# Where VectorE scales the next pair's softmax in a two-block transformer kernel: ahead of the weight splits, or at the head of its own iteration

**Trace summary.** The page is one execution under the profiler, slowest core; times in us unless marked ns, Lnnn a source line. Parts: engine busy times, 40 slices in busy tenths (PEclk is TensorE's granted clock), DMA queues, the critical chain, the costliest instruction groups (busy, mean ns, idle before and its releaser), DMA issues.

```text
span 3405.5 us, 54474 instructions
## 1 busy us (share of the span) xinstructions
PE 3267.3 (96%) x21910; PEld 3029.0 (89%) x21910; DVE 2073.3 (61%) x3174; ACT 1514.1 (44%) x2095; POOL 29.3 (1%) x44
## 2 busy tenths in 40 slices
PE   7999998999999988999888999999999999999998
PEld 7999988999999988998888988888888888888886
DVE  3458966555554456675445578867766566666666
ACT  4454444544444334434334444454444444444444
POOL 0000000000000000000000000000000000000000
PEclk9999999999999999999989999999999999999999
DMA  9335534455555533433133466656666866666663
GB/s 277 145 126 184 179 133 166 175 183 185 184 178 181 189 132 124 161 137 136 63 120 140 167 204 210 210 198 230 226 226 219 306 243 240 246 242 241 246 215 137
DMA packets 108255, 638.72 MB, mean 188 GB/s; under 512 B 11616, under 2 KB 28160, under 8 KB 38960
## 3 DMA queue, kind: packets, MB, share of 16 engines
q1 hardware_dynamic: 100368, 591.44, 48.9%
q0 software_dynamic: 7472, 44.57, 3.8%
q10 hardware_dynamic: 240, 0.25, 0.0%
HBM read 597.42 MB, written 38.80 MB: 187 GB/s over the span
## 4 chain that ended last, share of the span: by engine, by line
PE 90%; DVE 6%; ACT 2%; DMA 1%; issue 1%; DVEq 0%; ACTq 0%; SPq 0%
PE bank L358 14%; PE bank L360 14%; PE bank L375 14%; PE bank L359 14%; PE bank L376 7%; PE bank L999 7%; PE bank L997 7%; PE bank L998 7%; PE bank L966 2%; DVE wlo L343 2%; PE bank L497 1%; ACT whi L337 1%; PE bank L494 1%; DMA raw<-stream 1%; DVE dacc L1067 1%
## 5 line engine op out<-in xcount | busy, mean ns | idle before, releaser
L343 DVE TENSOR_TENSOR wlo<-raw,whi 128x1024 fp32r<-128x1024 f32 x1056 | 1287.8, 1225 | 1179.4 <-ACT whi L337 1176.5
L337 ACT CAST whi<-raw 128x1024 fp32r<-128x1024 f32 x1056 | 1104.6, 1049 | 1309.4 <-PE bank L360 782.6
L358 PE MATMUL bank<-xboth,whi 128*128 128x256 f32 x3312 | 948.9, 286 | 40.7 <-DVE xboth L1228 24.1
L359 PE MATMUL bank<-xboth,whi 128*128 128x256 f32 x3312 | 942.1, 284 | 0.0
L360 PE MATMUL bank<-xboth,wlo 128*128 128x256 f32 x3312 | 942.0, 284 | 0.0
L375 PE MATMUL bank<-xboth,whi 128*128 128x512 f32 x2048 | 727.0, 399 | 0.0
L358 PEld LDWEIGHTS bank<-xboth,whi 128*128 128x128 f32 x3312 | 641.6, 194 | 43.3 <-issue 40.5
L359 PEld LDWEIGHTS bank<-xboth,whi 128*128 128x128 f32 x3312 | 641.4, 194 | 0.7
L360 PEld LDWEIGHTS bank<-xboth,wlo 128*128 128x128 f32 x3312 | 640.7, 193 | 0.0
L376 PE MATMUL bank<-xboth,wlo 128*128 128x256 f32 x2048 | 573.1, 280 | 0.0
L375 PEld LDWEIGHTS bank<-xboth,whi 128*128 128x128 f32 x2048 | 384.7, 188 | 89.8
(11 more groups left out here) (348 smaller groups left out, 2995.8 us busy)
## 6 DMA issues: line engine op xcount, KB each, us to landing
raw<-stream SPq DMA_DIRECT2D x528, 1024.0 KB, 4.8
up_activations<-ust SPq DMA_DIRECT2D x128, 128.0 KB, 5.1
gate_matrix<-gstage POOLq DMA_DIRECT2D x8, 2048.0 KB, 14.4
gslice<-gate_matrix POOLq DMA_DIRECT2D x8, 2048.0 KB, 10.7
uin<-up_activations SPq DMA_DIRECT2D x32, 512.0 KB, 5.7
relative_band<-cband POOLq DMA_DIRECT2D x1, 3072.0 KB, 37.4
xraw<-xt SPq DMA_DIRECT2D x1, 2048.0 KB, 7.6
cbias<-relative_band POOLq DMA_DIRECT2D x1, 2048.0 KB, 20.7
```

The costliest lines, as they stand in the source:

```text
L337: nc.scalar.copy(whi[b.half][:, k, :], raw[b.raw][:, k, :]).then_inc(hi_done, 1)
L343: nc.vector.tensor_tensor(wlo[b.half][:, k, :], raw[b.raw][:, k, :], whi[b.half][:, k, :].bitcast(f32), ALU.subtract).then_inc(lo_done, 1)
L358: nc.tensor.matmul(o, whi[b.half][:, k, :], rhi[:, r, :], start=i == 0, stop=False)
L359: nc.tensor.matmul(o, whi[b.half][:, k, :], rlo[:, r, :], start=False, stop=False)
```

**Old kernel.**

| | before |
|---|---|
| median of 3 runs | 3407.22 us |
| the profiled execution, its own time | 3407.22 us |
| its span | 3405.5 us |
| TensorE matmuls busy | 3267.3 us (96%) |
| VectorE busy | 2073.3 us (61%) |
| ScalarE busy | 1514.1 us (44%) |
| mean granted TensorE clock | 0.981 |
| first attention, transposes of the probabilities (L508) | 136.6 to 251.9 us |
| second attention, the same | 1612.4 to 1726.8 us |

**Task.**

```python
# first block: sliding window, relative bias, a sink in the denominator
logits = jnp.einsum('bnqhgd,bnkhd->bnhgqk', qb, k_band).astype(jnp.float32)
logits = logits * (HEAD_DIM ** -0.5) + band_bias[None, None]
logits = jnp.where(mask[None, :, None, None], logits, jnp.float32(-1e30))
probs = jax.nn.softmax(jnp.concatenate([logits, sink], axis=-1), axis=-1)[..., :-1]
o = jnp.einsum('bnhgqk,bnkhd->bnqhgd', probs.astype(v.dtype), v_band)
...
# second block: causal, with a decay from the running sum of the forget gates
s = jnp.einsum('bqhd,bkhd->bhqk', q[:, qs:qe], k[:, :qe]).astype(jnp.float32)
s = s + cum[:, :, qs:qe, None] - cum[:, :, None, :qe]
p = jax.nn.softmax(jnp.where(mask, s, -jnp.inf), axis=-1)
outs.append(jnp.einsum('bhqk,bkhd->bqhd', p.astype(v.dtype), v[:, :qe]))
```

**Modification.** In VectorE's part of both attentions the scaling of a pair (reciprocal of the sum, and two multiplies for each head, with the sink's addition ahead in the first attention) stood in a function, called for pair 0 before the loop and for pair c+1 in iteration c right behind the maxima of pair c+1. Now it stands at the head of iteration c for pair c; the maxima of pair c+1 stay where they were. So the scaling of pair c+1 comes behind `beside(c, 0)`, the two moves of the outputs, and `beside(c, 1)`. Nothing else is changed, on VectorE or on another engine.

```diff
-            def scaled(c):
+            maxima(0)
+            for c in range(WC):
                 for par in range(2):
                     den = small[:, 8 * par + 4:8 * par + 6]
                     dve.wait_ge(sem("att_exp"), exps_before(name) + 4 * c + 2 * par + 2)
...
                     nc.vector.tensor_scalar(prob[par][:, 0, :], prob[par][:, 0, :], den[:, 0:1], None, ALU.mult)
                     nc.vector.tensor_scalar(prob[par][:, 1:3, :], prob[par][:, 1:3, :], den[:, 1:2], None,
                                             ALU.mult).then_inc(sem("att_prob"), 1)
-            maxima(0)
-            scaled(0)
-            for c in range(WC):
                 if c + 1 < WC:
                     maxima(c + 1)
-                    scaled(c + 1)
                 beside(c, 0)
                 for par in range(2):
                     p0, p1 = 64 * par, 64 * par + 64
```

**After the run.** New time over old: 1.0155, so slower.

| | before | after |
|---|---|---|
| median of 4 runs (lowest to highest) | 3407.48 us (3406.85 to 3409.88) | 3460.82 us (3460.76 to 3461.58) |
| ratio, 95% interval | | 1.0155 (1.0143 to 1.0168) |
| span of the profiled execution | 3405.5 us | 3456.9 us |
| TensorE matmuls busy | 3267.3 us | 3286.3 us |
| VectorE busy | 2073.3 us | 2072.9 us |

The kernel became 1.55% slower. VectorE does the same work, and the loss stands where VectorE's order was changed: 39.8 us in the first attention and 11.8 us in the second, 51.5 us together before rounding, and the two spans differ by 51.4 us. Outside the two stages times differ by 1 to 2 us, with opposite signs.

What follows compares the result with a forecast made beforehand. TensorE was taken to bound both attention stages; losses of 31 + 1 + 12 + 10 + 1 = 55 us (44 without the clock's share) gave a forecast of 3,461 us, range 3,444 to 3,474.

Steps and rivals of the forecast that it cites:

- first attention, waiting: First attention: TensorE waits for the later scaling, 31 us over seven iterations, plus about 1 us for the gating multiply.
- first attention, clock: First attention: idle times of 3 to 5 us lower the granted clock nearly each time, 7 x 1.5 = 10 us.
- second attention, waiting: Second attention: scaling follows the copy of the outputs, about 1.7 us more for each of seven iterations, 12 us.
- second attention, clock: Second attention: the added idle time costs 1 us more through a lower granted clock.
- TensorE had no idle time ahead of the transposes in the first attention, and nothing else to do in a gap: First attention: transposes started right behind the weight block, at 170.67; nothing on TensorE is left to fill a wait.
- The delay is set by the last half split, which hangs on TensorE: First attention: VectorE's last split can't end before 173.28, behind ScalarE's cast and TensorE's block; 2.0 us of scaling follows.
- 4.4 us an iteration of waiting in the first attention: First attention: last transposes start at about 175.3 instead of 171.0, moving the scores by about 4.4 us; seven iterations, 31 us.
- The gating multiply adds about 1 us in the last three iterations: First attention: the gating multiply standing before the scaling in the last three iterations adds about 1 us.
- Nothing is given back later: After both attentions: none of the 55 us is regained, since VectorE leaves the stage as late as TensorE.
- VectorE, free of the scaling, might run ahead and make the change harmless: Rival, both attentions: VectorE scales before TensorE asks, about 3,405 us; given little chance (within 0.2%: 0.03).

**Why the prediction was right.**

It forecast 3,461 us, in a range from 3,444 to 3,474, by a sum of 55 us of losses; the kernel took 3460.82 us, against 3407.48 before.

The main cause: VectorE's scaling of the next pair's probabilities was put behind a weight split that can't end before TensorE has ended its own block, so TensorE, which had run from block to transposes without a gap, stood idle 3.25 to 3.6 us in each of seven iterations of the first attention. That stage went from 114.8 to 154.5 us. With the scaling put back ahead of this one split, and behind all the rest, the first attention ran at the old pace of 16.12 us a pair and the kernel took 3419.27 us; what then remained was the second attention's loss (113.6 to 125.4 us by the change). There the scaling was put behind the copies of the outputs, for which TensorE already waited.

Waiting and clock were told apart by giving TensorE multiplications of the identity by itself, which nothing reads, to do in its waits ("filled" below). The granted clock then stayed at 1.00: the changed kernel filled took 3438.22 us in place of 3460.82, and the kernel before, filled in the second attention, 3398.64 us in place of 3409.27, its median beside that run.

| term | forecast | measured | by what |
|---|---|---|---|
| first attention, waiting | 31 + 1 us | 28.7 us | changed kernel filled, 143.5 us, against before, 114.8 |
| first attention, clock | 10 us | 11.0 us | changed kernel, 154.5 us unfilled, 143.5 filled |
| second attention, waiting | 12 us | 9.4 us | changed kernel filled, 114.8 us, against before filled, 105.4 |
| second attention, clock | 1 us | 2.4 us | loss of clock 10.6 us now, 8.2 us before |
| sum | 55 us | 51.5 us | the spans differ by 51.4 us, the medians by 53.3 |

- **TensorE had no idle time ahead of the transposes in the first attention, and nothing else to do in a gap.** Held: the stage went from 16.12 us a pair to 21.1 to 23.0. But only the part of a delay counts that lies behind the end of TensorE's block: with the scaling put back ahead of the last split it came two half splits and two moves later than before, and cost nothing.
- **The delay is set by the last half split, which hangs on TensorE.** Held, and not merely the amount of work on VectorE: with the scaling between the two halves of that split, 4.6 of the 5.8 us of splits and moves that the change put ahead of the scaling still stood ahead of it, and only 7.7 us of 39.8 were lost (3427.40 us for the kernel).
- **4.4 us an iteration of waiting in the first attention.** A little too much: at full clock an iteration grew by 4.0 us (20.11 - 16.12). The forecast's own figures, 175.3 - 171.0, give 4.3. It also took 2.0 us for scaling two heads from a place where VectorE stood behind ScalarE's exponentials for each head. In its new place the exponentials were done 13 us earlier, and two heads take 1.8 us (177.65 to 179.44).
- **The gating multiply adds about 1 us in the last three iterations.** Held: 20.45 - 20.11 = 0.34 us, three times.
- **1.7 us an iteration of waiting in the second attention, the time to scale two heads behind the copies.** Too much by a quarter: 9.4 / 7 = 1.34 us. TensorE doesn't wait for both heads: its idle time ahead of the first head's transposes grew by 1.15 us only (2.07 to 3.22), and those transposes run while the second head is being scaled.
- **The clock falls after the idle time nearly each time and costs 7 x 1.5 = 10 us in the first attention.** Held, and a little too small. After the idle time it was 0.50, and filling the waits kept it at 1.00 and gave back 11.0 us, between 1.0 and 2.6 us behind each of six waits. The loss behind the seventh, 1.7 us by its clock of 0.57 over 4 us, lies outside the stage time. The 11.0 us can't be less waiting, as the transposes are still released by the scaling.
- **1 us more of clock in the second attention.** Too small: 2.4 us.
- **Nothing is given back later.** Held as far as can be seen: the stretch between the attentions took 1363.0 us against 1361.1, and the rest 1678.2 against 1679.4. In the four further kernels, which don't differ between the attentions, the first of these stretches took 1357.3 to 1364.6 us, so a few microseconds either way would not show.
- **VectorE, free of the scaling, might run ahead and make the change harmless.** It didn't: before each of the four half splits of an iteration it still stood 1.36 to 3.02 us waiting for ScalarE's cast, which waited for TensorE.

The two waiting terms were each some 3 us too large and the clock's some 2 us too small in all, and this partly cancels in the sum. The mechanism was right; that the figure was met to a microsecond is luck. The sum of 55 us on the 3407.2 us that was known would be 3,462 (3,461 follows from the span of 3405.5 us), the stages lost 51.5 us, and the medians differ by 53.3.

**What to carry to other kernels.**

In the list of an in-order engine, look at each step for what it waits for: whatever the busiest engine needs next must not stand behind a step that waits for that same engine's present work, for such a pair makes a loop of waits, and the gap is then the time of its steps: in this kernel 3.25 us for a cast, a half split and the scaling of one head. The step may stand behind work that ends sooner: 3.3 us of it cost nothing here. When pricing a new gap on TensorE, add to the gap what the granted clock loses behind it: in the first attention it was 11.0 us on 28.7 us of waiting, more than a third. A gap that is there already may be worth filling or removing for the same reason: the clock behind the waits of 2.07 us in the second attention was 8.2 us of the kernel before.

**What the runs showed of the hardware.**

- The clock's fall doesn't need the waits of over 3 us of the changed kernel. In the second attention of the kernel before, waits of 2.07 us were followed by a granted clock of 0.57 in one stretch and 1.00 after the same wait an iteration later. Of the six iterations between such waits five took 16.57 to 16.64 us and one 14.97; with the waits filled all took 14.96. So each fall cost 1.6 to 1.7 us, 8.2 us in all, and one wait in six cost nothing; no run shows what decides between them. Waits of 0.44 and 0.31 us in each iteration of the first attention (the scaling between the two halves of the last split) left it at 1.00.
- Multiplying the identity by itself in those waits of 2.07 us, 49 times in all, made the kernel before faster: 3398.64 us against 3409.27 measured beside it, ratio 0.9966 (0.9954 to 0.9979). TensorE did more work and the kernel took less time.
